# Adding the residual of one row tile by accumulating transfers into the output

### What does this kernel compute?

```python
    x = x + rmsnorm(m @ w_out, g_mix_post)
    h = rmsnorm(x, g_ffn_pre)
    z = jnp.square(jax.nn.relu(h @ w_ff1))
    return x + rmsnorm(z @ w_ff2, g_ffn_post)
```

### Which lines change?

The residual of tile 1 is spilled into the rows of the output `y_prompt` instead of `xres_dram`, and is not loaded back. ScalarE scales the halves of tile 1 as before, the second one now behind the root of tile 2 instead of ahead of it. GpSimd then adds each half to the output's rows with an accumulating transfer; its two additions and SyncE's two stores of tile 1 are left out, and GpSimd waits for the transfers at the end.

```diff
-POOL_PARTS = ((), ((0, D // 2), (D // 2, D)), ())
+ADD_TILE = 1
+ADD_PARTS = ((0, D // 2), (D // 2, D))
...
             for t in range(TT):
                 for c0, c1 in DVE_PARTS[t]:
-                    ready[0] += 1
-                    sp.wait_ge(out_ready, ready[0])
+                    ready += 1
+                    sp.wait_ge(out_ready, ready)
                     store_out(t, c0, c1)
-                for c0, c1 in POOL_PARTS[t]:
-                    ready[1] += 1
-                    sp.wait_ge(out_pool, ready[1])
-                    store_out(t, c0, c1)
-            sp.wait_ge(stored, 16 * sum(ready))
+            sp.wait_ge(stored, 16 * ready)
...
                         if cg == 3:
-                            if t == 2:
-                                scaled_half(1)
                             root(3, t)
-                            if t == 1:
-                                scaled_half(0)
+                            if t >= ADD_TILE:
+                                scaled_half(t - ADD_TILE)
...
-                dve.wait_ge(x_back_landed, 16 * TT)
+                dve.wait_ge(x_back_landed, 32)
...
                 pool.wait_ge(x2_ready, 2 * t + 2)
-                pool.dma_start(xres_dram[t], xres[:, t, :]).then_inc(x_spilled, 16)
+                home = yp_v[:, t, :] if t == ADD_TILE else xres_dram[t]
+                pool.dma_start(home, xres[:, t, :]).then_inc(x_spilled, 16)
...
-            for t in range(TT):
+            for t in (0, 2):
                 pool.dma_start(x_back[:, t, :], xres_dram[t]).then_inc(x_back_landed, 16)
-            pool.wait_ge(x_back_landed, 16 * TT)
-            for t in range(TT):
-                for n, (c0, c1) in enumerate(POOL_PARTS[t]):
-                    pool.wait_ge(half_scaled, n + 1)
-                    nc.gpsimd.tensor_tensor(z_gain[:, t, c0:c1], z_gain[:, t, c0:c1], x_back[:, t, c0:c1],
-                                            ALU.add).then_inc(out_pool, 1)
+            for n, (c0, c1) in enumerate(ADD_PARTS):
+                pool.wait_ge(half_scaled, n + 1)
+                pool.dma_start(yp_v[:, ADD_TILE, c0:c1], z_gain[:, ADD_TILE, c0:c1],
+                               accum_op=ALU.add).then_inc(out_added, 16)
+            pool.wait_ge(out_added, 32)
             pool.wait_ge(k_stored, 256)
             pool.wait_ge(v_stored, 256)
```

More of the change, by code:

```diff
@@ L405, in streaming_encoder @@
         scale_ready, half_scaled = sem("scale_ready"), sem("half_scaled")
-        out_ready, out_pool = sem("out_ready"), sem("out_pool")
+        out_ready, out_added = sem("out_ready"), sem("out_added")
         pool_stored, logf_stored = sem("pool_stored"), sem("logf_stored")
@@ L581, in store_out @@
                              z_gain[:, t, c0:c1]).then_inc(stored, 16)
-            ready = [0, 0]
+            ready = 0
             for t in range(TT):
                 for c0, c1 in DVE_PARTS[t]:
-                    ready[0] += 1
-                    sp.wait_ge(out_ready, ready[0])
+                    ready += 1
+                    sp.wait_ge(out_ready, ready)
                     store_out(t, c0, c1)
-                for c0, c1 in POOL_PARTS[t]:
-                    ready[1] += 1
-                    sp.wait_ge(out_pool, ready[1])
-                    store_out(t, c0, c1)
-            sp.wait_ge(stored, 16 * sum(ready))
+            sp.wait_ge(stored, 16 * ready)
         @block.tensor
@@ L1483, in scaled_half @@
             def scaled_half(n):
[L1484 to L1487, removed]
+                t = ADD_TILE
+                c0, c1 = ADD_PARTS[n]
+                act.wait_ge(o_gained, 3 * TT + t + 1)
+                act.wait_ge(scale_ready, t + 1)
+                nc.scalar.mul(z_gain[:, t, c0:c1], z_gain[:, t, c0:c1], rstd[:, 3, t:t + 1]).then_inc(half_scaled, 1)
             def y_square(cg, t):
```

### Where does the old version spend its time?

One profiled execution on the slowest core, in us unless ns is written; L12 is line 12 of the kernel. 1 busy time (PEld: TensorE's weight loads), 2 busy tenths in 40 slices (PEclk: granted clock), 3 DMA queues, 4 the chain that ended last, 5 costly groups with the idle time before them and its releaser, 6 DMA issues.

```text
span 1929.7 us, 27718 instructions
## 1 busy us (share of the span) xinstructions
PE 1899.3 (98%) x10426; PEld 1750.7 (91%) x10426; DVE 1087.6 (56%) x1455; ACT 769.1 (40%) x1048; POOL 255.3 (13%) x306
## 2 busy tenths in 40 slices
PE   8999999999999999999999999999999999999997
PEld 8999999989999998887989889899798898998985
DVE  5664444443333424447684765856847758568556
ACT  4444434343322323335543443534434435344333
POOL 1463233220010102000010000100100001001001
PEclk8999999999999999999999999999999999999999
DMA  7458888855443436434494573673945836738531
GB/s 208 120 137 191 189 195 149 191 137 137 124 130 125 128 129 220 158 127 142 144 229 162 141 216 115 153 214 87 239 143 129 225 121 144 216 89 227 188 142 66
DMA packets 222988, 305.18 MB, mean 158 GB/s; under 512 B 16337, under 2 KB 139441, under 8 KB 221200
## 3 DMA queue, kind: packets, MB, share of 16 engines
q1 hardware_dynamic: 195056, 235.98, 42.0%
q0 software_dynamic: 27808, 67.55, 15.4%
HBM read 278.52 MB, written 10.23 MB: 150 GB/s over the span
## 4 chain that ended last, share of the span: by engine, by line
PE 95%; DVE 3%; issue 0%; ACT 0%; DMA 0%; DVEq 0%; SPq 0%; ACTq 0%
PE ps L617 19%; PE ps L619 19%; PE ps L618 19%; PE ps L1090 7%; PE ps L1091 7%; PE ps L1092 7%; PE ps L644 4%; PE ps L643 4%; PE ps L645 4%; DVE w_lo L2232 1%; PE ps L797 1%; PE ps L863 0%; PE ps L814 0%; DVE acc_a L2299 0%; PE ps L785 0%
## 5 line engine op out<-in xcount | busy, mean ns | idle before, releaser
L617 PE MATMUL ps<-ht_hi,w_hi 128*128 128x384 f32 x2000 | 675.8, 338 | 6.9 <-DVE ht_lo L1728 3.4
L619 PE MATMUL ps<-ht_hi,w_lo 128*128 128x384 f32 x2000 | 670.0, 335 | 0.0
L618 PE MATMUL ps<-ht_lo,w_hi 128*128 128x384 f32 x2000 | 669.7, 335 | 0.0
L1683 DVE TENSOR_TENSOR w_lo<-w_raw,w_hi 128x1024 fp32r<-128x1024 f32 x181 | 232.9, 1291 | 342.0 <-ACT w_hi L1175 341.8
L617 PEld LDWEIGHTS ps<-ht_hi,w_hi 128*128 128x128 f32 x2000 | 376.6, 188 | 9.4 <-issue 5.3
L618 PEld LDWEIGHTS ps<-ht_lo,w_hi 128*128 128x128 f32 x2000 | 376.5, 188 | 0.5
L619 PEld LDWEIGHTS ps<-ht_hi,w_lo 128*128 128x128 f32 x2000 | 376.4, 188 | 0.0
L1175 ACT CAST w_hi<-w_raw 128x1024 fp32r<-128x1024 f32 x181 | 189.8, 1053 | 281.9 <-PE ps L619 221.0
L2232 DVE TENSOR_TENSOR w_lo<-w_raw,w_hi 128x1024 fp32r<-128x1024 f32 x170 | 207.0, 1222 | 150.9 <-ACT w_hi L1590 150.6
L1590 ACT CAST w_hi<-w_raw 128x1024 fp32r<-128x1024 f32 x170 | 178.9, 1053 | 248.0 <-PE ps L619 136.0
L2232 DVE TENSOR_TENSOR w_lo<-x_raw,w_hi 128x1024 fp32r<-128x1024 f32 x159 | 193.7, 1221 | 113.9 <-ACT w_hi L1590 109.0
(11 more groups left out here) (321 smaller groups left out, 1933.6 us busy)
## 6 DMA issues: line engine op xcount, KB each, us to landing
w_raw<-in_w_ff_dram SPq DMA_DIRECT2D x136, 512.0 KB, 5.7
w_raw<-in_w_in_dram SPq DMA_DIRECT2D x130, 512.0 KB, 7.8
x_raw<-in_w_ff_dram SPq DMA_DIRECT2D x120, 512.0 KB, 6.0
w_raw<-in_w_out_dram SPq DMA_DIRECT2D x32, 512.0 KB, 4.0
kc<-in_cache_k_dram POOLq DMA_DIRECT2D x8, 1024.0 KB, 12.5
vc<-in_cache_v_dram POOLq DMA_DIRECT2D x8, 1024.0 KB, 13.3
w_raw<-in_w_attn_up_dram SPq DMA_DIRECT2D x16, 512.0 KB, 3.5
w_raw<-in_w_ff_dram POOLq DMA_DIRECT2D x14, 512.0 KB, 6.7
```

Of the source, the lines that this page charges most:

```text
L617: pe.matmul(out, wh[:, k, cols], x_hi[:, kk, :], start=(kk == 0), stop=False)
L618: pe.matmul(out, wh[:, k, cols], x_lo[:, kk, :], start=False, stop=False)
L619: last = pe.matmul(out, wl[:, k, cols], x_hi[:, kk, :], start=False, stop=(kk == k_last))
L1683: nc.vector.tensor_tensor(w_lo[:, u % RING, :], w_raw[:, u % RAWS, :], f32(w_hi[:, u % RING, :]), ALU.subtract).then_inc(lo_ready, 1)
```

### How long did it take before?

| | before |
|---|---|
| median of 3 runs | 1931.35 us (1930.48 to 1931.4) |
| profiled execution, own time | 1931.3 us |
| its span | 1929.7 us |
| TensorE (PE) busy | 1899.3 us, 98% |
| VectorE (DVE) busy | 1087.6 us, 56% |
| ScalarE (ACT) busy | 769.1 us, 40% |
| GpSimd (POOL) busy | 255.3 us, 13% |
| chain that ended last | PE 95%, DVE 3% |
| DMA, HBM | read 278.52 MB, written 10.23 MB |

### What was predicted before the run?

The end was taken as a chain, not a throughput limit: the second accumulating transfer lands at 1927.2, plus a few tenths, so 1931.35 - 2.2 = 1929.2 us, with 8 chances in 10 of 1927.6 to 1931.6.

### Did it help?

The kernel needs nearly the same time, 0.2% more.

| | before | after |
|---|---|---|
| median | 1931.35 us (17 runs, 1930.04 to 1931.77) | 1934.87 us (17 runs, 1934.03 to 1935.56) |
| ratio to before | | 1.002, 95% interval 1.0013 to 1.0027 |
| profiled execution, its span | 1931.3, 1929.7 us | 1934.34, 1932.8 us |
| start of the last matmul | 1916.71 us | 1916.22 us |
| from there to the end of the span | 13.0 us | 16.6 us |

A forecast was written before the change was run, and what follows sets the result against it.

The forecast's parts named there:

- The additions on GpSimd held VectorE by 3.24 us: Last row tile: gain multiplication and norm factor held beside GpSimd's two additions; removing them ends VectorE's branch 2.16 + 1.08 us earlier.
- The end of the program costs "a few tenths" behind the last landing: Program end: a few tenths of a us added, estimated from the gap between the last store and the end.
- The second accumulating transfer lands 6.7 us after its issue: Middle tile's branch: issued by GpSimd at about 1920.5, landing 6.7 us later (5.5 to 9.7), so 1927.2 (1926.0 to 1930.2).
- The VectorE branch, whose last part SyncE stores, ends near 1926.5 us: Last tile's branch: ends 3.24 us earlier, last store landing near 1926.5; alone it gives a floor of 1928.1 us.
- the two branches: Tail: VectorE's last tile with SyncE's stores, and the middle tile's accumulating transfers, which end last by some 0.7 us.
- The strongest way to slower: Accumulating into the HBM output beside a megabyte of plain stores takes some 20 us, giving about 1942 us; slower chance 0.08.

### Why was the prediction wrong?

The change made the kernel 3.5 us slower (1931.35 to 1934.87 us), where a gain of 2.2 us, to 1929.2 us, was forecast. Two things stand one behind the other at its end. The output transfers of the middle tile became accumulating ones, which add to what lies in the output already, and the last of them landed 8.2 us after its issue. GpSimd, which waits for that landing, then spends 4.0 us in its closing drain, the instruction behind its last work that the end of the program waits for. Either is shown apart from the other. With nothing but a wait for the stores given to GpSimd in the kernel before, the time rose by 4.0 us, from 1931.01 to 1935.03. With plain transfers in place of the accumulating ones the changed kernel took 1929.93 us against 1931.01, though GpSimd's drain still ended it.

- **The additions on GpSimd held VectorE by 3.24 us: right.** With the additions gone the gain multiplication fell from 2.85 to 0.69 us and the norm's factor from 1.30 to 0.22 us. With the two transfers left out as well, the kernel took 1927.98 us against 1931.01 of the kernel before on the same chip, 3.0 us less. The Trainium skill says the same of the pair ("SBUF — State Buffer", section "SBUF: two separate sides"): a VectorE operation with two SBUF inputs and a GpSimd operation that reads SBUF take one port pair by an exclusive lock, and the loser waits for the whole instruction. The trace agrees: 2.85 us where 0.69 us is the work, a hold of 2.16 us beside a first addition of 2.34 us.
- **The end of the program costs "a few tenths" behind the last landing: this step failed, by 4 us.** It was read from SyncE, whose drain takes 13 ns. GpSimd's took 4.03 us after the change, and had taken 4.0 us after its last addition before it, ending at 1927.0, hidden behind SyncE's stores. The row was in the trace of the kernel before, among the closing instructions that no busy time counts. The Trainium skill ("VectorE: DVE Perf Modes", section "The DRAIN you can't avoid") gives about 12 ns for the drains that the runtime puts around a kernel, on all five engines. The drains here are booked to a line of the kernel itself; SyncE's 13 ns is near that figure, GpSimd's 4.0 us is not.
- **The second accumulating transfer lands 6.7 us after its issue: 1.5 us too little.** It took 8.2 us, beside the stores, while the first took 6.2. The 6.7 us came from transfers in the middle of the kernel, all of them into SBUF and not into the output; the 9.7 us taken as the worst covers it. All but 12 of the 288 packets had started by 1925.5 us, 5.3 us after the issue; the rest came on what looks like two engines of 16 and set the landing. Landing and drain together make the miss in the profiled tail: the transfer landed at 1928.4 us instead of 1927.2, with a last matmul that came 0.5 us earlier, so 1.7 us late, and the end came 4.4 us behind it instead of about 0.3. That is 5.8 us, against 1934.87 - 1929.2 = 5.7.
- **The VectorE branch, whose last part SyncE stores, ends near 1926.5 us: failed too.** (The 1926.5 is the end of the span less 3.24 us; for the landing it had to be about 1926.1.) VectorE's work ended 3.7 us earlier in the trace, but its stores were held behind the accumulating packets (0.04 MB of theirs against 0.70 MB in four microseconds) and SyncE was ready only at 1930.1. The prediction took the two branches to be independent; they share the DMA engines. With plain transfers of the same bytes SyncE was ready at 1925.7. So the drain was not the only fault: had it cost nothing, SyncE's late stores would have ended the program at about 1930.3 us instead of 1932.8, an estimate of 1932.4 us for the time, still over the 1931.35 of the kernel before. Letting SyncE instead of GpSimd wait for the accumulating transfers gave 1933.49 us, 2.5 us over the kernel before on that chip, since GpSimd's drain then lasted to 3.1 us behind their landing.
- **The strongest way to slower was named as an accumulating transfer of some 20 us: the wrong one.** It needed no such landing; 8.2 us and the drain were enough.

What stays open: why the drain takes 4 us, why it ended 3.1 us behind the landing when it had begun before it, and why the last packets of the second transfer were behind the others.

### What carries over to other kernels?

Read the closing drain of each engine before moving the last work of a program from one engine to another: it stands in no busy share, is hidden as long as another engine ends later, and here cost GpSimd 4.0 us and SyncE 13 ns. An addition moved into the transfer is off the compute engines but not free: here the accumulating form kept the DMA engines busy for more than twice as long as the plain one (32.8% against 13.2% of the same 20 us), and what was stored in that time waited.

### What did the runs show of the hardware that was not expected?

- GpSimd's drain took 3.9 to 4.0 us, counted from the end of its last work or wait, in the five kernels in which none of its transfers was then under way. In the one kernel in which two were outstanding it took 11.1 us and ended 3.1 us after their landing.
- An accumulating transfer of 512 KB from SBUF into HBM took 6.2 and 8.2 us where a plain one took 2.9 and 3.8; issuing it took 0.87 us of GpSimd instead of 0.54.
- Plain stores issued on SyncE's queue moved 12 packets in the four microseconds in which GpSimd's accumulating queue moved 192. Once most of those were through, the last of the stores came slowly. The DMA view of 1928 to 1930 us of the kernel after shows 34 packets, whose single records form two series side by side again, as if the two engines that were last with the accumulating packets were last with the stores too:

```profile
q1 hardware_dynamic: 34, 0.08, 9.6%
```
